# Two-layer streaming encoder: the HGRN2 chunk loop is split in two halves that run one chunk apart, its output norm goes from one per head and four chunks to one per chunk and four heads, and the forget gate's Sigmoid becomes a Tanh

## Chip, cores, metric

One Trainium2 chip, all 8 cores. Each core computes one of the 8 batch rows, with the same program and no traffic between cores. The time is the device time in microseconds of the slowest core.

## The reference, cut to what matters

Each of the two layers is a mixer, a gated MLP and a gated per-layer embedding, each with a residual. The change lies in the mixer's first branch:

```python
h = rmsnorm(x, g_mix[i])
zq, zf, zi, zog, zglu, zga, zgb = jnp.split(h @ w_in[i], SPLITS, axis=-1)
log_f = jnp.logaddexp(jnp.log(lb), jnp.log1p(-lb) + jax.nn.log_sigmoid(zf))
k_in = -jnp.expm1(log_f)
q = jax.nn.silu(zq)
o = hgrn2_recurrence(q, k_in, zi, log_f)     # 4 heads of 128
o = rmsnorm(o, hg_norm_g[i])                 # over each head's 128 channels
o = o * jax.nn.silu(zog)
y_a = o @ w_br_a[i]

def step(state, inp):                        # one chunk, one head
    cum = jnp.cumsum(gb, axis=-2)
    o_inter = einsum("tk,kv->tv", qb * exp(cum), state)
    scores = einsum("tk,sk,tsk->ts", qb, kb, decay)
    o_intra = einsum("ts,sv->tv", scores, vb)
    new_state = exp(last) * state + einsum("sk,sv->kv", kb * exp(last - cum), vb)
    return new_state, o_inter + o_intra
```

Since log_f is the logarithm of lb + (1 - lb) * sigmoid(zf), f can also be written (lb + (1 - lb) / 2) + (1 - lb) / 2 * tanh(zf / 2).

## The kernel before, in words

The sequence of 2048 is done in two halves of 1024 columns, channels on the 128 partitions, and the two layers one after the other: four passes in all, each of mixer (L443), ffn (L694) and ple (L770). Every operation is recorded in program order by small helpers (mm L276, act L280, tt L289, stt L293, ts L297, cp L305), which is why the profile shows helper lines; each engine then executes its own list strictly in that order, and waits on a semaphore where an operand or a buffer comes from another engine. A write that depends on the same engine's write before it also waits on a semaphore. Tiles of the scratch memory all show as "arena" and PSUM tiles as "ps". Weights come through five slots on GpSimd's DMA queue; a slot's next load is issued when its last matmul is done.

The mixer goes through these stages:

- **Gate stage** (L476 to L513), eight rounds, one for each head and half of the columns. A round has 32 matmuls: 8 each for f, q, V of one chunk, and the output gate. ScalarE does Sigmoid on f, Ln, a small Exp, two large Exps, then Silu on q and Silu on the output gate (result sog). VectorE does f from the sigmoid (`ts(A ...)`, L488), k = 1 - f (L489), the running sum (L491), a 4-wide copy, the subtraction of the chunk's middle value, another 4-wide copy, the products QT and KT (L503, L504) and the cast of V out of PSUM (L509), in this order. PSUM tiles are taken in turn from eight.
- **Recurrence** (L529 to L572), eight chunks of 128, all four heads together (512 columns). Per chunk: VectorE scales the state S32 into Sp32 (L534); ScalarE casts it to bf16 (Sb, L535); TensorE makes four transposes of KT (L537), which ScalarE copies to Ktok; eight matmuls for the scores; VectorE multiplies these by the causal mask in two pieces, into smT (L549, L551); TensorE makes the output per head as Vtok times smT plus Sb times QT (L555, L556) into one of four PSUM banks, a bank per head, 128 columns per chunk; four matmuls for the key-value product (L559); VectorE adds that to Sp32 and scales the sum into S32 (L560, L561).
- **Norm of the output** (L562 to L572), after chunks 3 and 7: for each head, over its bank of 512 columns, Square on ScalarE, a matmul with ones for the sum over channels, Ln and Exp on ScalarE, then on VectorE the scaling (L571) and the product with sog into og (L572).
- **Convolution branch**: GLU projections (L596, L599), a 31-tap convolution as matmuls with diagonal weights, a layer norm; then the gated merge, which reads og (L663), and the output projection.

Of the kernel before, what the change touches and what calls it, by code (L numbers as in the profile page):

```python
# [6 lines left out]
F32 = mybir.dt.float32  # L7
# [143 lines left out]
def build_nc(n_layers=DEPTH, stop=None, sub=None):  # L151
# [21 lines left out]
    with ExitStack() as es:  # L173
# [106 lines left out]
        def act(out_t, out_ap, in_t, in_ap, func, bias=None, scale=None, rd=()):  # L280
            kw = {}
            if bias is not None:
                kw["bias"] = bias
            if scale is not None:
                kw["scale"] = scale
            P.op("act", lambda e: e.activation(out=out_ap, in_=in_ap, func=func, **kw),  # L286
                 reads=[in_t] + list(rd), writes=[out_t])

        def tt(out_t, out_ap, a_t, a_ap, b_t, b_ap, op, eng="dve"):  # L289
            P.op(eng, lambda e: e.tensor_tensor(out=out_ap, in0=a_ap, in1=b_ap, op=op),  # L290
                 reads=[a_t, b_t], writes=[out_t])
# [119 lines left out]
        tt(lbt, lbt.ap[:, 0, :], lbt, lbt.ap[:, 3, :], lbt, lbt.ap[:, 0, :], ALU.mult)  # L411

        def lb_ap(l, hd):
            if l == 0:
                return lbc.ap[:, 0, hd:hd + 1], lbc.ap[:, 1, hd:hd + 1], lbc
            return lbt.ap[:, 0, hd:hd + 1], lbt.ap[:, 1, hd:hd + 1], lbt

# [25 lines left out]
        def mixer(l, hf, W):  # L443
            cvl = cv[l]
            og = [AR(hd * 2048, 2048, BF16, "og%d" % hd) for hd in range(4)]
            ucs = [AR(8192 + cc * 2048, 2048, BF16, "ucs%d" % cc) for cc in range(4)]
# [5 lines left out]
            Vtok = [AR(32768 + j * 1024, 1024, BF16, "V%d" % j) for j in range(8)]  # L452
            sog = [AR(40960 + hd * 2048, 2048, BF16, "sog%d" % hd) for hd in range(4)]
            Ktok = [AR(49152 + i * 1024, 1024, BF16, "Ktok%d" % i) for i in range(2)]
            Sb = AR(51200, 1024, BF16, "Sb")
            smT = [AR(52224 + i * 1024, 1024, BF16, "smT%d" % i) for i in range(2)]
            Sp32 = AR(54272, 2048, F32, "Sp32")
            for i in range(2):
                mset(smT[i], smT[i].ap.rearrange("p (h v) -> p h v", h=4)[64:128, :, 0:64], 0.0)
            elc = AR(56320, 128, F32, "elc")  # L460
            emc = AR(56448, 128, F32, "emc")
            mm_ = AR(56576, 128, F32, "m")
            ngm = AR(56704, 128, F32, "negm")
            tmp = [[AR(57344 + (s * 5 + i) * 2048, 2048, F32, "tmp%d_%d" % (s, i)) for i in range(5)] for s in range(2)]
            elc3 = elc.ap.rearrange("p (h c) -> p h c", h=4)
            emc3 = emc.ap.rearrange("p (h c) -> p h c", h=4)
            m3 = mm_.ap.rearrange("p (h c) -> p h c", h=4)
            ngm3 = ngm.ap.rearrange("p (h c) -> p h c", h=4)

# [6 lines left out]
            for hd in range(4):  # L476
                lb_a, oml_a, lb_t = lb_ap(l, hd)
                for t_ in range(2):
# [6 lines left out]
                    for kc in range(8):  # L485
                        mm(pq, pq.ap, wq, wqv[:, kc, hd * 128:(hd + 1) * 128], h[kc], h[kc].ap[:, sl], kc == 0, kc == 7, kc == 7)
                    act(A, A.ap, pf, pf.ap, AF.Sigmoid)
                    ts(A, A.ap, A, A.ap, oml_a, lb_a, ALU.mult, ALU.add, rd=[lb_t])  # L488
# [22 lines left out]
                    for kc in range(8):  # L511
                        mm(pz, pz.ap, wg, wgv[:, kc, hd * 128:(hd + 1) * 128], h[kc], h[kc].ap[:, sl], kc == 0, kc == 7, kc == 7)
                    act(sog[hd], sog[hd].ap[:, sl], pz, pz.ap, AF.Silu)  # L513
            wrel(W["f"])
# [8 lines left out]
            pb = ps_state["tiles"]  # L523
            ob_ = [pb[0], pb[1], pb[2], pb[3]]
            p_sc, p_kv, p_ss, p_tr = pb[4], pb[5], pb[6], pb[7]
            p_trb = p_tr.ap.bitcast(BF16)
            S3v = S32.ap.rearrange("p (h v) -> p h v", h=4)
            Sp3v = Sp32.ap.rearrange("p (h v) -> p h v", h=4)
            for c in range(8):  # L529
                cs = slice(c * 128, (c + 1) * 128)  # L530
                pos = c % 4
                kt = Ktok[c % 2]
                sm = smT[c % 2]
                tt(Sp32, Sp3v, S32, S3v, emc, emc3[:, :, c:c + 1].to_broadcast([128, 4, 128]), ALU.mult)  # L534
                act(Sb, Sb.ap, Sp32, Sp32.ap, AF.Copy)  # L535
                for hd in range(4):
# [16 lines left out]
                for hd in range(4):  # L553
                    hs = slice(hd * 128, (hd + 1) * 128)
                    mm(ob_[hd], ob_[hd].ap[:, pos * 128:(pos + 1) * 128], Vtok[c], Vtok[c].ap[:, hs], sm, sm.ap[:, hs], True, False, False)  # L555
                    mm(ob_[hd], ob_[hd].ap[:, pos * 128:(pos + 1) * 128], Sb, Sb.ap[:, hs], QT[hd], QT[hd].ap[:, cs], False, True, True)  # L556
                for hd in range(4):
                    hs = slice(hd * 128, (hd + 1) * 128)
                    mm(p_kv, p_kv.ap[:, hs], kt, kt.ap[:, hs], Vtok[c], Vtok[c].ap[:, hs], True, True, hd == 3)  # L559
                tt(Sp32, Sp32.ap, p_kv, p_kv.ap, Sp32, Sp32.ap, ALU.add)  # L560
                tt(S32, S3v, Sp32, Sp3v, elc, elc3[:, :, c:c + 1].to_broadcast([128, 4, 128]), ALU.mult)  # L561
                if pos == 3:  # L562
                    t_ = c // 4
                    sl = slice(t_ * 512, (t_ + 1) * 512)
                    for hd in range(4):
                        osq, osd, ot32 = osq_[hd % 2], osd_[hd % 2], ot32_[hd % 2]
                        act(osq, osq.ap, ob_[hd], ob_[hd].ap, AF.Square)
                        mm(p_ss, p_ss.ap, ones, ones.ap, osq, osq.ap, True, True, True)
                        act(osd, osd.ap, p_ss, p_ss.ap, AF.Ln, bias=EPS, scale=1.0 / 128)
                        act(osd, osd.ap, osd, osd.ap, AF.Exp, scale=-0.5)  # L570
                        stt(ot32, ot32.ap, ob_[hd], ob_[hd].ap, cvl.ap[:, C_HGN:C_HGN + 1], osd, osd.ap, ALU.mult, ALU.mult, rd=[cvl])  # L571
                        tt(og[hd], og[hd].ap[:, sl], ot32, ot32.ap, sog[hd], sog[hd].ap[:, sl], ALU.mult)  # L572

# [72 lines left out]
            for ob in range(2):  # L646
# [4 lines left out]
                for oi in range(4):  # L651
# [8 lines left out]
                    for t_ in range(2):  # L660
                        sl = slice(t_ * 512, (t_ + 1) * 512)
                        for kc in range(4):
                            mm(pC, pC.ap[:, sl], wbr, brav[:, kc, os_], og[kc], og[kc].ap[:, sl], kc == 0, kc == 3, kc == 3)  # L663
                    act(sa, sa.ap, pA, pA.ap, AF.Sigmoid)
# [248 lines left out]
```

How the kernel before makes its waits and increments, by code:

```python
    def _wait(self, eng, deps):  # L59
        for k, v in deps.items():
            if self.seen[eng].get(k, 0) >= v:
                continue
            self.seen[eng][k] = v
            sem = self.sem[k] if isinstance(k, str) else k
            self.q[eng].append(lambda e, sem=sem, v=v: e.wait_ge(sem, v))
# [23 lines left out]
    def op(self, eng, fn, reads=(), writes=(), inc=True):  # L89
        self._wait(eng, self._deps(eng, reads, writes))
        if inc:
            self.cnt[eng] += 1
            c = self.cnt[eng]
            sem = self.sem[eng]
            self.q[eng].append(lambda e, fn=fn, sem=sem: fn(e).then_inc(sem, 1))
        else:
            c = self.cnt[eng] + 1
            self.q[eng].append(fn)
        for t in reads:
            if t.r.get(eng, 0) < c:
                t.r[eng] = c
        for t in writes:
            t.w = (eng, c)
            t.r = {}
# [1 line left out]
    def dma(self, eng, fn, out_t=None, in_t=None, sem_t=None):  # L106
        reads = [in_t] if in_t is not None else []
        writes = [out_t] if out_t is not None else []
        self._wait(eng, self._deps(eng, reads, writes))
        st = out_t if out_t is not None else sem_t
        if st.dsem is None:
            st.dsem = self.new_sem()
        st.dcnt += 16
        sem, v = st.dsem, st.dcnt
        self.q[eng].append(lambda e, fn=fn, sem=sem: fn(e).then_inc(sem, 16))
        if out_t is not None:
            out_t.w = (sem, v)
            out_t.r = {}
        if in_t is not None:
            in_t.r[sem] = v
```

## Time and profile before

| | |
|---|---|
| time before, median of 2 runs | 3288.91 us (3217.06 and 3360.77) |
| profiled execution, its time | 3217.33 us |
| its span, slowest core (core 0) | 3215.7 us |
| spans of the 8 cores | 3197.3 to 3215.7 us |
| TensorE matmul busy | 2412.5 us (75%) |
| VectorE busy | 1549.0 us (48%) |
| ScalarE busy | 1165.9 us (36%) |
| table loads of ScalarE | 145, 186.0 us |

The profiled execution is one run, and its time is the slowest core's span plus about 2 us around it. Busy shares are averages over the whole span; a stage can be bound by an engine whose share over all is low. In the rows below a line number is that of the helper or of the statement, "x12" means that twelve like instructions are merged into one row, and the bracket tells how long the engine was idle before the row and what released it.

### The profile page before, as it was taken

The page shows a single profiled execution, that of the slowest core. Times are in us where ns is not written, and L with a number is a line of the kernel's source. Part 1 is how long each engine was busy: PE and PEld are TensorE (multiplying, and loading weights), DVE is VectorE, ACT ScalarE, POOL GpSimd, SP SyncE. Part 2 cuts the span into 40 slices and gives each one's busy share as a digit, 9 for nine tenths or more (in the row PEclk, how much of TensorE's full clock was granted, in tenths as well). Part 3 has the DMA queues.
Part 4 walks back from the last instruction along what each step waited for, and adds up shares of the span by engine and source line. Part 5 has one row for each costly group of instructions (what it writes and reads, how often), then busy time and mean ns, then how long its engine had stood idle before and what let it go on. Part 6 is the DMA issues. An engine that isn't in the chain of part 4 may idle for free.

```text
span 3215.7 us, 30503 instructions; the slowest of 8 cores (3197.3 to 3215.7 us)
## 1 busy us (share of the span) xinstructions
PE 2412.5 (75%) x10328; PEld 1052.8 (33%) x10528; DVE 1549.0 (48%) x2409; ACT 1165.9 (36%) x1435; POOL 147.1 (5%) x169
## 2 busy tenths in 40 slices
PE   4667888778756798878674878887857488978785
PEld 1233333333223343333232333332323233433332
DVE  3544346643554435662555433665245543366624
ACT  2632325521552413550264141454035414145402
POOL 0000000010000000000000000000000000000000
PEclk9868989998867898999895999898978588989897
DMA  8301243244231043334402106232540310523341
GB/s 179 53 5 22 40 66 53 36 55 66 48 53 27 1 64 59 54 49 60 75 11 42 27 7 98 38 51 37 79 105 1 53 27 1 92 40 51 47 67 53
DMA packets 173224, 160.00 MB, mean 50 GB/s; under 512 B 3600, under 2 KB 165776, under 8 KB 173072
## 3 DMA queue, kind: packets, MB, share of 16 engines
q0 software_dynamic: 165584, 140.55, 29.6%
q1 hardware_dynamic: 7488, 17.49, 1.7%
q8 instruction: 87, 1.43, 0.2%
q14 instruction: 65, 0.53, 0.1%
HBM read 290.18 MB, written 8.39 MB: 93 GB/s over the span
## 4 chain that ended last, share of the span: by engine, by line
PE 44%; DVE 19%; ACT 18%; issue 13%; DMA 4%; DVEq 1%; ACTq 0%; SPq 0%; another core or an unknown queue 0%; POOLq 0%
PE ps L277 44%; ACT arena L286 14%; DVE arena L290 7%; DVE arena L294 6%; ACT L286 4%; DVE h_sb L294 3%; DMA outT<-arena 1%; DVE arena L491 1%; DVE arena L299 1%; DMA ws_sb<-w_br_a 1%; DMA ws_sb<-w_br_b 1%; DMA x_sb<-xT 1%; DVE S L290 1%; DVE arena L302 1%; DVEq L65 0%
## 5 line engine op out<-in xcount | busy, mean ns | idle before, releaser
L277 PE MATMUL ps<-h_sb,ws_sb 128*128 128x512 bf16 x5514 | 1341.0, 397 | 212.9 <-ACT arena L286 162.5
L277 PEld LDWEIGHTS ps<-h_sb,ws_sb 128*128 128x128 bf16 x5632 | 562.0, 101 | 973.9 <-issue 383.5
L286 ACT ACTIVATE arena<-ps 128x1024 bf16<-128x1024 f32 (+4 forms) x500 | 409.6, 827 | 796.5 <-PE ps L277 444.3
L277 PE MATMUL ps<-arena,ws_sb 128*128 128x512 bf16 x2512 | 583.4, 386 | 78.4 <-DVE arena L290 42.9
L294 DVE SCALAR_TENSOR_TENSOR arena<-arena,cv_sb 128x1024 f32<-128x1024 bf16 x352 | 432.3, 1280 | 142.2 <-ACT arena L286 142.2
L277 PE MATMUL ps<-arena 128*128 128x512 bf16 (+3 forms) x1612 | 317.7, 347 | 112.4 <-DVE arena L290 58.4
L290 DVE TENSOR_TENSOR arena<-arena 128x512 f32<-128x512 f32 (+2 forms) x320 | 279.2, 888 | 213.2 <-ACT arena L286 200.2
L277 PEld LDWEIGHTS ps<-arena,ws_sb 128*128 128x128 bf16 x2560 | 252.8, 99 | 392.9 <-issue 103.8
L286 ACT ACTIVATE arena<-ps,cv_sb 128x1024 f32<-128x1024 f32 (+1 forms) x240 | 256.3, 1068 | 326.5 <-PE ps L277 326.4
L277 PE MATMUL ps<-arena,ones 128*128 128x512 bf16 x312 | 136.9, 532 | 304.7 <-ACT arena L286 190.9
L286 ACT ACTIVATE arena<-arena 128x512 f32<-128x512 f32 (+3 forms) x388 | 259.6, 691 | 203.6 <-DVE arena L290 133.3
L286 ACT ACTIVATE arena<-x_sb 128x512 bf16<-128x512 f32 x128 | 75.6, 622 | 546.6 <-PE ps L277 354.8
L290 DVE TENSOR_TENSOR arena<-arena,ps 128x1024 f32<-128x1024 f32 x96 | 116.9, 1221 | 288.3 <-PE ps L277 206.4
L277 PEld LDWEIGHTS ps<-arena 128*128 128x128 bf16 x1632 | 167.1, 112 | 257.6 <-issue 127.2
L286 ACT ACT_TABLE_LOAD x145 | 186.0, 1283 | 147.9 <-PE ps L277 96.8
L290 DVE TENSOR_TENSOR x_sb<-ps,x_sb 128x1024 f32<-128x1024 f32 x64 | 78.4, 1224 | 331.3 <-PE ps L277 331.3
L277 PEld LDWEIGHTS ps<-arena,ones 128*128 128x128 bf16 x320 | 33.4, 106 | 400.5 <-issue 395.8
L299 DVE TENSOR_SCALAR arena<-ident,cv_sb 128x128 bf16<-128x128 bf16 x496 | 125.6, 254 | 80.2 <-PE ps L277 27.4
L294 DVE SCALAR_TENSOR_TENSOR h_sb<-x_sb,cv_sb,arena 128x512 bf16<-128x512 f32 x192 | 129.3, 746 | 68.8 <-ACT arena L286 68.8
L294 DVE SCALAR_TENSOR_TENSOR arena<-ps,cv_sb,arena 128x512 f32<-128x512 f32 (+1 forms) x64 | 48.0, 751 | 122.1 <-ACT arena L286 122.1
L306 DVE COPY stash<-arena 128x2 bf16<-128x2 bf16 x88 | 16.7, 190 | 147.3 <-ACT arena L286 147.3
L338 POOL DMA_DIRECT2D ws_sb<-w_up x48 | 42.1, 876 | 879.3 <-PE ps L277 878.9
(42 smaller groups left out, 605.7 us busy)
## 6 DMA issues: line engine op xcount, KB each, us to landing
ws_sb<-w_in POOLq DMA_DIRECT2D x40, 1024.0 KB, 12.2
ws_sb<-w_up POOLq DMA_DIRECT2D x40, 1024.0 KB, 9.8
ws_sb<-w_down POOLq DMA_DIRECT2D x32, 704.0 KB, 7.3
x_sb<-xT SPq DMA_DIRECT2D x16, 512.0 KB, 25.9
ws_sb<-w_out POOLq DMA_DIRECT2D x8, 1024.0 KB, 14.0
ws_sb<-w_ple_gate POOLq DMA_DIRECT2D x8, 1024.0 KB, 11.1
outT<-arena SPq DMA_DIRECT2D x32, 256.0 KB, 2.4
ws_sb<-w_br_a POOLq DMA_DIRECT2D x8, 512.0 KB, 11.7
```

The lines of the kernel that those rows point to most:

```text
L277: P.op("pe", lambda e: e.matmul(out_ap, l_ap, r_ap, start=start, stop=stop), reads=[l_t, r_t], writes=[out_t], inc=inc)
L286: P.op("act", lambda e: e.activation(out=out_ap, in_=in_ap, func=func, **kw), reads=[in_t] + list(rd), writes=[out_t])
L290: P.op(eng, lambda e: e.tensor_tensor(out=out_ap, in0=a_ap, in1=b_ap, op=op), reads=[a_t, b_t], writes=[out_t])
L294: P.op("dve", lambda e: e.scalar_tensor_tensor(out=out_ap, in0=a_ap, scalar=scalar, in1=b_ap, op0=op0, op1=op1), reads=[a_t, b_t] + list(r ...
L299: P.op(eng, lambda e: e.tensor_scalar(out=out_ap, in0=a_ap, scalar1=s1, scalar2=None, op0=op0), reads=[a_t] + list(rd), writes=[out_t])
L302: P.op(eng, lambda e: e.tensor_scalar(out=out_ap, in0=a_ap, scalar1=s1, scalar2=s2, op0=op0, op1=op1), reads=[a_t] + list(rd), writes=[out_t])
L306: P.op(eng, lambda e: e.tensor_copy(out=out_ap, in_=in_ap), reads=[in_t], writes=[out_t])
L338: return e.dma_start(out=sap[:, 0:k * ncol].rearrange("p (k n) -> p k n", k=k), in_=src[l, :, c0:c0 + ncol].rearrange("(k p) n -> p k n", ...
L491: P.op("dve", lambda e, C=C, B=B: e.tensor_tensor_scan(out=C.ap, data0=smask.ap, data1=B.ap, initial=0.0, op0=ALU.mult, op1=ALU.add), read ...
```

## The change

- In the gate stage, Sigmoid(f) becomes Tanh(f / 2), with the two constants of the following multiply-add prepared once at the start (lbs). The output gate's Silu writes into one tile sogX, ordered by chunk, then head.
- The chunk loop is split into hg_pre(c) (transposes, Ktok, scores, mask, key-value product) and hg_rec(c) (state, output, norm). hg_pre(c + 1) is recorded ahead of hg_rec(c). Scores, key-value product, Sb and the output have two buffers each; the output of one chunk, four heads side by side, takes one PSUM bank.
- hg_rec updates the state ahead of the output's matmuls, and normalises the chunk's output at its end, all four heads in one set of operations: 8 norms per pass of 512 columns each, as before, but one after each chunk.
- Ktok, Sb, smT, Sp32 and small tiles lie at other addresses; og is one tile.

```diff
@@ -410,10 +416,13 @@
         tt(lbt, lbt.ap[:, 1, :], lbt, lbt.ap[:, 2, :], lbt, lbt.ap[:, 0, :], ALU.mult)
         tt(lbt, lbt.ap[:, 0, :], lbt, lbt.ap[:, 3, :], lbt, lbt.ap[:, 0, :], ALU.mult)
 
+        ts(lbs, lbs.ap[:, 0, 0, :], lbc, lbc.ap[:, 1, :], 0.5, None, ALU.mult)
+        tt(lbs, lbs.ap[:, 0, 1, :], lbs, lbs.ap[:, 0, 0, :], lbc, lbc.ap[:, 0, :], ALU.add)
+        ts(lbs, lbs.ap[:, 1, 0, :], lbt, lbt.ap[:, 1, :], 0.5, None, ALU.mult)
+        tt(lbs, lbs.ap[:, 1, 1, :], lbs, lbs.ap[:, 1, 0, :], lbt, lbt.ap[:, 0, :], ALU.add)
+
         def lb_ap(l, hd):
-            if l == 0:
-                return lbc.ap[:, 0, hd:hd + 1], lbc.ap[:, 1, hd:hd + 1], lbc
-            return lbt.ap[:, 0, hd:hd + 1], lbt.ap[:, 1, hd:hd + 1], lbt
+            return lbs.ap[:, l, 1, hd:hd + 1], lbs.ap[:, l, 0, hd:hd + 1], lbs
 
         NSCR = 57344
 
...
@@ -442,7 +451,8 @@
 
         def mixer(l, hf, W):
             cvl = cv[l]
-            og = [AR(hd * 2048, 2048, BF16, "og%d" % hd) for hd in range(4)]
+            og_all = AR(0, 8192, BF16, "og")
+            ogv = og_all.ap.rearrange("p (h t) -> p h t", h=4)
             ucs = [AR(8192 + cc * 2048, 2048, BF16, "ucs%d" % cc) for cc in range(4)]
...
@@ -450,22 +460,18 @@
             QT = [AR(16384 + hd * 2048, 2048, BF16, "QT%d" % hd) for hd in range(4)]
             KT = [AR(24576 + hd * 2048, 2048, BF16, "KT%d" % hd) for hd in range(4)]
             Vtok = [AR(32768 + j * 1024, 1024, BF16, "V%d" % j) for j in range(8)]
-            sog = [AR(40960 + hd * 2048, 2048, BF16, "sog%d" % hd) for hd in range(4)]
+            sogX = AR(40960, 8192, BF16, "sogX")
+            sogv = sogX.ap.rearrange("p (c h t) -> p c h t", c=8, h=4)
             Ktok = [AR(49152 + i * 1024, 1024, BF16, "Ktok%d" % i) for i in range(2)]
-            Sb = AR(51200, 1024, BF16, "Sb")
-            smT = [AR(52224 + i * 1024, 1024, BF16, "smT%d" % i) for i in range(2)]
-            Sp32 = AR(54272, 2048, F32, "Sp32")
+            Sb2 = [AR(51200 + i * 1024, 1024, BF16, "Sb%d" % i) for i in range(2)]
+            smT = [AR(53248 + i * 1024, 1024, BF16, "smT%d" % i) for i in range(2)]
+            Sp32 = AR(55296, 2048, F32, "Sp32")
             for i in range(2):
                 mset(smT[i], smT[i].ap.rearrange("p (h v) -> p h v", h=4)[64:128, :, 0:64], 0.0)
-            elc = AR(56320, 128, F32, "elc")
-            emc = AR(56448, 128, F32, "emc")
...
             tmp = [[AR(57344 + (s * 5 + i) * 2048, 2048, F32, "tmp%d_%d" % (s, i)) for i in range(5)] for s in range(2)]
@@ -484,7 +490,7 @@
                     pq = ps()
                     for kc in range(8):
                         mm(pq, pq.ap, wq, wqv[:, kc, hd * 128:(hd + 1) * 128], h[kc], h[kc].ap[:, sl], kc == 0, kc == 7, kc == 7)
-                    act(A, A.ap, pf, pf.ap, AF.Sigmoid)
+                    act(A, A.ap, pf, pf.ap, AF.Tanh, scale=0.5)
                     ts(A, A.ap, A, A.ap, oml_a, lb_a, ALU.mult, ALU.add, rd=[lb_t])
                     ts(G, G.ap, A, A.ap, -1.0, 1.0, ALU.mult, ALU.add)
                     act(B, B.ap, A, A.ap, AF.Ln)
...
@@ -510,7 +516,7 @@
                     pz = ps()
                     for kc in range(8):
                         mm(pz, pz.ap, wg, wgv[:, kc, hd * 128:(hd + 1) * 128], h[kc], h[kc].ap[:, sl], kc == 0, kc == 7, kc == 7)
-                    act(sog[hd], sog[hd].ap[:, sl], pz, pz.ap, AF.Silu)
+                    act(sogX, sogv[:, t_ * 4:(t_ + 1) * 4, hd, :], pz, pz.ap.rearrange("p (c t) -> p c t", c=4), AF.Silu)
...
@@ -521,18 +527,17 @@
             ps_state["mode"] = None
             ps_mode("single")
             pb = ps_state["tiles"]
-            ob_ = [pb[0], pb[1], pb[2], pb[3]]
-            p_sc, p_kv, p_ss, p_tr = pb[4], pb[5], pb[6], pb[7]
+            p_o = [pb[0], pb[1]]
+            p_scs = [pb[2], pb[3]]
+            p_kvs = [pb[4], pb[5]]
+            p_ss, p_tr = pb[6], pb[7]
             p_trb = p_tr.ap.bitcast(BF16)
             S3v = S32.ap.rearrange("p (h v) -> p h v", h=4)
             Sp3v = Sp32.ap.rearrange("p (h v) -> p h v", h=4)
-            for c in range(8):
+
+            def hg_pre(c):
                 cs = slice(c * 128, (c + 1) * 128)
-                pos = c % 4
-                kt = Ktok[c % 2]
-                sm = smT[c % 2]
-                tt(Sp32, Sp3v, S32, S3v, emc, emc3[:, :, c:c + 1].to_broadcast([128, 4, 128]), ALU.mult)
-                act(Sb, Sb.ap, Sp32, Sp32.ap, AF.Copy)
+                kt, sm, p_sc, p_kv = Ktok[c % 2], smT[c % 2], p_scs[c % 2], p_kvs[c % 2]
                 for hd in range(4):
                     P.op("pe", lambda e, hd=hd, cs=cs: e.transpose(p_trb[:, hd * 128:(hd + 1) * 128], KT[hd].ap[:, cs], ident.ap),
                          reads=[KT[hd], ident], writes=[p_tr], inc=(hd == 3))
@@ -552,24 +557,32 @@
                    mask, mask.ap[0:64, 0:64].unsqueeze(1).to_broadcast([64, 4, 64]), ALU.mult)
                 for hd in range(4):
                     hs = slice(hd * 128, (hd + 1) * 128)
-                    mm(ob_[hd], ob_[hd].ap[:, pos * 128:(pos + 1) * 128], Vtok[c], Vtok[c].ap[:, hs], sm, sm.ap[:, hs], True, False, False)
-                    mm(ob_[hd], ob_[hd].ap[:, pos * 128:(pos + 1) * 128], Sb, Sb.ap[:, hs], QT[hd], QT[hd].ap[:, cs], False, True, True)
+                    mm(p_kv, p_kv.ap[:, hs], kt, kt.ap[:, hs], Vtok[c], Vtok[c].ap[:, hs], True, True, hd == 3)
+
+            def hg_rec(c):
+                cs = slice(c * 128, (c + 1) * 128)
+                sm, p_kv, po, Sb = smT[c % 2], p_kvs[c % 2], p_o[c % 2], Sb2[c % 2]
+                tt(Sp32, Sp3v, S32, S3v, emc, emc3[:, :, c:c + 1].to_broadcast([128, 4, 128]), ALU.mult)
+                act(Sb, Sb.ap, Sp32, Sp32.ap, AF.Copy)
+                tt(S32, S32.ap, p_kv, p_kv.ap, Sp32, Sp32.ap, ALU.add)
+                tt(S32, S3v, S32, S3v, elc, elc3[:, :, c:c + 1].to_broadcast([128, 4, 128]), ALU.mult)
                 for hd in range(4):
                     hs = slice(hd * 128, (hd + 1) * 128)
-                    mm(p_kv, p_kv.ap[:, hs], kt, kt.ap[:, hs], Vtok[c], Vtok[c].ap[:, hs], True, True, hd == 3)
-                tt(Sp32, Sp32.ap, p_kv, p_kv.ap, Sp32, Sp32.ap, ALU.add)
-                tt(S32, S3v, Sp32, Sp3v, elc, elc3[:, :, c:c + 1].to_broadcast([128, 4, 128]), ALU.mult)
-                if pos == 3:
-                    t_ = c // 4
-                    sl = slice(t_ * 512, (t_ + 1) * 512)
-                    for hd in range(4):
-                        osq, osd, ot32 = osq_[hd % 2], osd_[hd % 2], ot32_[hd % 2]
-                        act(osq, osq.ap, ob_[hd], ob_[hd].ap, AF.Square)
-                        mm(p_ss, p_ss.ap, ones, ones.ap, osq, osq.ap, True, True, True)
-                        act(osd, osd.ap, p_ss, p_ss.ap, AF.Ln, bias=EPS, scale=1.0 / 128)
-                        act(osd, osd.ap, osd, osd.ap, AF.Exp, scale=-0.5)
-                        stt(ot32, ot32.ap, ob_[hd], ob_[hd].ap, cvl.ap[:, C_HGN:C_HGN + 1], osd, osd.ap, ALU.mult, ALU.mult, rd=[cvl])
-                        tt(og[hd], og[hd].ap[:, sl], ot32, ot32.ap, sog[hd], sog[hd].ap[:, sl], ALU.mult)
+                    mm(po, po.ap[:, hs], Vtok[c], Vtok[c].ap[:, hs], sm, sm.ap[:, hs], True, False, False)
+                    mm(po, po.ap[:, hs], Sb, Sb.ap[:, hs], QT[hd], QT[hd].ap[:, cs], False, True, hd == 3)
+                osq, osd, ot32 = osq_[c % 2], osd_[c % 2], ot32_[c % 2]
+                act(osq, osq.ap, po, po.ap, AF.Square)
+                mm(p_ss, p_ss.ap, ones, ones.ap, osq, osq.ap, True, True, True)
+                act(osd, osd.ap, p_ss, p_ss.ap, AF.Ln, bias=EPS, scale=1.0 / 128)
+                act(osd, osd.ap, osd, osd.ap, AF.Exp, scale=-0.5)
+                stt(ot32, ot32.ap, po, po.ap, cvl.ap[:, C_HGN:C_HGN + 1], osd, osd.ap, ALU.mult, ALU.mult, rd=[cvl])
+                tt(og_all, ogv[:, :, cs], ot32, ot32.ap.rearrange("p (h t) -> p h t", h=4), sogX, sogv[:, c, :, :], ALU.mult)
+
+            hg_pre(0)
+            for c in range(8):
+                if c + 1 < 8:
+                    hg_pre(c + 1)
+                hg_rec(c)
 
             if sub == 'hgrn':
                 return
...
@@ -660,7 +673,7 @@
                     for t_ in range(2):
                         sl = slice(t_ * 512, (t_ + 1) * 512)
                         for kc in range(4):
-                            mm(pC, pC.ap[:, sl], wbr, brav[:, kc, os_], og[kc], og[kc].ap[:, sl], kc == 0, kc == 3, kc == 3)
+                            mm(pC, pC.ap[:, sl], wbr, brav[:, kc, os_], og_all, ogv[:, kc, sl], kc == 0, kc == 3, kc == 3)
                     act(sa, sa.ap, pA, pA.ap, AF.Sigmoid)
                     tt(t1, t1.ap, sa, sa.ap, pC, pC.ap, ALU.mult)
                     pB, pD = ps2(), ps2()
```

## Rows read from the trace of the kernel before

**Rows 1.** Span and mean granted TensorE clock, by core.

```profile
core 0: 3215.7 us, clock 0.866
```

**Rows 2.** Busy time by stretch: start:end, length, engines (instructions), granted clock, DMA share, GB/s.

```profile
840.00:928.00 88.00, 60.31 (x250) 25.16 (x254) 42.11 (x75) 60.11 (x80) 3.46 (x4) 0.89 0.27 40
928.00:987.00 59.00, 29.23 (x196) 21.09 (x199) 33.63 (x57) 22.88 (x39) 0.74 (x1) 0.50 0.09 13
```

**Rows 3.** Chain of waits through one gate round: start us, length us, engine.

```profile
82.99 1.28 ACT L286
84.28 0.61 ACT arena L286
84.98 0.56 DVE arena L302
85.61 1.28 ACT L286
86.90 0.64 ACT arena L286
...
91.24 1.28 ACT L286
92.54 1.08 ACT arena L286 x2
93.64 1.28 ACT L286
```

**Rows 4.** Timeline of VectorE in that round: start, length, instruction [idle before <-releaser].

```profile
82.58 1.29 DVE L290 TENSOR_TENSOR arena<-arena 128x512 bf16<-128x512 f32 x2 [2.26 <-ACT arena L286]
83.79 0.68 DVE L306 CAST arena<-ps 128x512 bf16<-128x512 f32 x1
```

**Rows 5.** Timeline: TensorE between gate stage and recurrence, second pass.

```profile
927.44 0.48 PE L537 MATMUL ps<-ident,arena 128*128 128x128 bf16 x3 [15.69 <-ACT arena L286]
```

**Rows 6.** Timeline of chunks 0 to 2 of the recurrence, first pass.

```profile
149.88 0.94 DVE L290 TENSOR_TENSOR arena<-ps,mask 128x256 bf16<-128x256 f32 x2 [0.71 <-PE ps L277]
...
154.20 0.69 DVE L290 TENSOR_TENSOR arena<-S,arena 128x512 f32<-128x512 f32 x1
154.80 0.94 DVE L290 TENSOR_TENSOR arena<-ps,mask 128x256 bf16<-128x256 f32 x2
155.09 0.63 ACT L286 ACTIVATE arena<-arena 128x512 bf16<-128x512 f32 x1 [4.72 <-DVE arena L290]
...
155.89 1.46 PE L277 MATMUL ps<-arena 128*128 128x128 bf16 x12 [1.71 <-DVE arena L290]
...
157.14 0.63 PE L537 MATMUL ps<-ident,arena 128*128 128x128 bf16 x4
...
157.52 0.69 DVE L290 TENSOR_TENSOR arena<-ps,arena 128x512 f32<-128x512 f32 x1 [1.78 <-PE ps L277]
157.56 1.53 PE L277 MATMUL ps<-arena 128*128 128x64 bf16 x8
...
159.11 0.69 DVE L290 TENSOR_TENSOR arena<-S,arena 128x512 f32<-128x512 f32 x1
```

**Rows 7.** Timeline of the norm after chunk 3, and the last norm's matmul.

```profile
167.69 1.28 ACT L286 ACT_TABLE_LOAD   x1 [0.88 <-PE ps L277]
...
170.21 0.58 ACT L286 ACTIVATE arena<-ps 128x512 bf16<-128x512 f32 x1
...
170.93 0.58 PE L277 MATMUL ps<-arena,ones 128*128 128x512 bf16 x1 [3.75 <-ACT arena L286]
171.61 0.60 ACT L286 ACTIVATE arena<-ps 128x512 f32<-128x512 f32 x1 [0.83 <-PE ps L277]
...
173.03 0.75 DVE L294 SCALAR_TENSOR_TENSOR arena<-ps,cv_sb,arena 128x512 f32<-128x512 f32 x1 [1.08 <-ACT arena L286]
...
173.89 0.69 DVE L290 TENSOR_TENSOR arena<-arena 128x512 bf16<-128x512 f32 x1
...
179.87 0.69 DVE L290 TENSOR_TENSOR arena<-S,arena 128x512 f32<-128x512 f32 x1
...
205.55 0.59 PE L277 MATMUL ps<-arena,ones 128*128 128x512 bf16 x1 [2.10 <-ACT arena L286]
```

More of the change, by code:

```diff
@@ L187, in build_nc @@
         lbc_sb = es.enter_context(nc.sbuf_tensor("lbc", [128, 2, 4], F32))
+        hsm_sb = es.enter_context(nc.sbuf_tensor("hsm", [128, 3, 32], F32))
+        lbs_sb = es.enter_context(nc.sbuf_tensor("lbs", [128, 2, 2, 4], F32))
         pss = [es.enter_context(nc.psum_tensor("ps%d" % i, [128, 1024], F32)) for i in range(4)]
@@ L204, in build_nc @@
         lbc = Tl(lbc_sb[:], "lbc")
+        elc = Tl(hsm_sb[:, 0, :], "elc")
+        emc = Tl(hsm_sb[:, 1, :], "emc")
+        mm_ = Tl(hsm_sb[:, 2, :], "m")
+        lbs = Tl(lbs_sb[:], "lbs")
         ps_live = []
@@ L452, in mixer @@
             Vtok = [AR(32768 + j * 1024, 1024, BF16, "V%d" % j) for j in range(8)]
-            sog = [AR(40960 + hd * 2048, 2048, BF16, "sog%d" % hd) for hd in range(4)]
+            sogX = AR(40960, 8192, BF16, "sogX")
+            sogv = sogX.ap.rearrange("p (c h t) -> p c h t", c=8, h=4)
             Ktok = [AR(49152 + i * 1024, 1024, BF16, "Ktok%d" % i) for i in range(2)]
-            Sb = AR(51200, 1024, BF16, "Sb")
-            smT = [AR(52224 + i * 1024, 1024, BF16, "smT%d" % i) for i in range(2)]
-            Sp32 = AR(54272, 2048, F32, "Sp32")
+            Sb2 = [AR(51200 + i * 1024, 1024, BF16, "Sb%d" % i) for i in range(2)]
+            smT = [AR(53248 + i * 1024, 1024, BF16, "smT%d" % i) for i in range(2)]
+            Sp32 = AR(55296, 2048, F32, "Sp32")
             for i in range(2):
                 mset(smT[i], smT[i].ap.rearrange("p (h v) -> p h v", h=4)[64:128, :, 0:64], 0.0)
-            elc = AR(56320, 128, F32, "elc")
-            emc = AR(56448, 128, F32, "emc")
-            mm_ = AR(56576, 128, F32, "m")
-            ngm = AR(56704, 128, F32, "negm")
             tmp = [[AR(57344 + (s * 5 + i) * 2048, 2048, F32, "tmp%d_%d" % (s, i)) for i in range(5)] for s in range(2)]
@@ L467, in mixer @@
             m3 = mm_.ap.rearrange("p (h c) -> p h c", h=4)
-            ngm3 = ngm.ap.rearrange("p (h c) -> p h c", h=4)
             if hf == 0:
```

## The prediction, made before the changed kernel was run

> **What bounds the kernel now.** I read the list of cores first: the slowest core spans 3215.7 us at a mean granted clock of 0.866 [rows 1], and the profiled execution took 3217.33 us. The sum below is made against that run. It lies next to the lower of the two runs shown; their median, 3288.91, is only the middle between 3217.06 and 3360.77, so my figure is for a run like the profiled one.
>
> The change touches two stages that every one of the four passes has, so I cut a pass into stretches [rows 2]. The gate stage takes some 88 us, TensorE busy 60 and ScalarE 60; the recurrence 59 us, with no engine over 34 us busy. Neither is bound by one engine's work; both by a chain of hand-overs. The chain of waits shows which.
>
> In the gate stage a round takes 93.64 - 82.99 = 10.65 us and never leaves ScalarE for long [rows 3]: a table load (rows "ACT L286" without a tile, 1.28 us), Sigmoid 0.61, VectorE's multiply-add, a second load, Ln, the scan on VectorE, the Exps, a third load, two Silus, and round again. TensorE runs ahead as far as its eight PSUM buffers let it, and after its last projection stood idle for 15.69 us until the gates were through [rows 5]. So each microsecond taken from this chain counts. TensorE's 60.31 us over the stretch [rows 2] are 7.5 us per round, and become the bound only below that.
>
> In the recurrence a chunk takes 159.11 - 154.20 = 4.91 us [rows 6]: state scaled, both mask products, hand-over to TensorE, twelve matmuls in 1.46, and VectorE, idle for 1.78, adds the key-value product. After four chunks the norms of four heads follow, so that the next state scaling comes at 179.87. The first of the pass starts 0.69 + 0.70 ahead of the mask products at 149.88, near 148.49; four chunks with their norms thus take 31.4 us, or 7.85 per chunk. The granted clock of this stretch is 0.50, the 1.2 GHz level [rows 2].
>
> **The split chunk loop, its period.** In hg_rec the state update no longer waits for TensorE, since the key-value product is a chunk old: the 1.78 us of idle goes. But what is late next is the norm, which now sits in every chunk, and it is queued: VectorE executes in order, and ahead of the mask products of chunk c + 2 and the state scaling of chunk c + 1 stand the two norm operations of chunk c, which wait for ScalarE's Exp. So the next chunk cannot begin before this chunk's norm has ended. From the start of one state scaling:
> - to the cast Sb: 155.09 - 154.20 = 0.89; the cast 0.63 [rows 6]; hand-over to TensorE 170.93 - (170.21 + 0.58) = 0.14 [rows 7];
> - the first output matmul doesn't need Sb, seven of eight are left: twelve took 1.46 and their reader started 157.52 - 155.89 = 1.63 after their start [rows 6]; seven at 0.12 and 0.17 to the reader are 1.02. Square starts at 2.68;
> - Square, matmul with ones, Ln, Exp, up to the scaling on VectorE: 173.03 - 170.21 = 2.82; its successor starts 0.86 later [rows 7]. That is 6.36;
> - the next independent VectorE operation starts about 0.61 after a start of that length [rows 7]: 179.87, against a product that began at 179.26 by the same spacing; 6.97. The two mask products, 0.94 less 0.09 of overlap [rows 6], come first: 0.85.
>
> Together 7.82 us per chunk, against 7.85 before. The removed wait is paid back by seven exposed norms: before, four norms cost 31.4 - 4 x 4.91 = 11.8 us, one table load among them, as they overlapped each other; now each norm of 512 columns is exposed from end to end. TensorE's part of a chunk, transposes 0.63, scores 1.53, key-value 0.49, output 0.98 and the sum 0.58 [rows 6, 7], is 4.2 us and fits under the chain; so does the Ktok copy on ScalarE, which stands behind Exp and ahead of the next cast.
>
> **Its beginning and end.** hg_pre(1) is recorded ahead of hg_rec(0). After the first mask products (149.88) TensorE must do the key-value product 0.49, the transposes (0.42 to the first score) and the scores 1.53 before the second mask products, at 152.33; the first state scaling comes 0.85 later, at 153.18 instead of 148.49. Then six periods (46.92), one table load ahead of the first Ln (1.29 [rows 7]; it existed before too), and a last period without mask products (6.97) put the last state scaling at 208.36, and the last matmul with ones at 208.36 + 2.68 + 0.60 + 0.14 = 211.78. Before, that matmul started at 205.55 [rows 7], and the GLU matmuls follow it in both kernels. So the recurrence becomes 6.2 us longer per pass, 24.9 us in four. Bounds: if the eight output matmuls with alternating operands take as long as twelve, 0.6 more per period; if they and the sum run shorter at a higher clock than 0.50, 0.4 less. Over 28 periods that is +17 and -11 us. I take 7.82, since the rows are of these very operations at the clock of the stretch.
>
> **Tanh.** An activation of this size took 0.61 for Sigmoid and 0.64 for Ln [rows 3], so Tanh itself costs nothing new. What can change is the table loads. The trace has no Tanh. From the rows: Ln and Exp share a table, Silu and Sigmoid don't, Silu and Ln don't. Three cases follow.
> (a) Tanh is in Silu's table. The load at 82.99 goes, but only part of it comes back. VectorE is late next: the products QT and KT start at 82.58 and 0.61 later, the cast of V at 83.79 [rows 4], so the multiply-add can't start before 84.39, where it started at 84.98 [rows 3]. Gain 0.59 per round, in seven rounds of a pass, and 1.29 in one round of the first pass where weights came late: 27 x 0.59 + 1.29 = 17.2 us. Sum: 3217.3 + 24.9 - 17.2 = 3225.
> (b) Tanh is in the table of Ln and Exp. Then the load after the multiply-add goes, which nothing covers, and in a pass's first round Sigmoid's own too, as the input norm has left the table of Ln and Exp in place: 9 x 1.29 in each pass, 46.4 us. Sum: 3196.
> (c) Tanh is in neither: three loads as before. Sum: 3242.
> The row gives a switch as 84.28 - 82.99 = 1.29 us from the end of one activation to the start of the next. The Trainium skill (ScalarE: Activation LUTs, "What ACT_TABLE_LOAD costs") counts a drain in and has some 2.66 us for each switch; by that the 36 loads of (b) would save 96 us, an estimate, and the trace disagrees with it.
> I take (a) as likeliest: two of Tanh's neighbours in the queue are Silus, and the gain needs only that one pair.
>
> Small parts at nothing: four 4-wide operations at the start (VectorE idle until the input has come), the reordered sogX and og (same element counts; a slower strided Silu of 0.1 us would be 3 us in all), the new addresses.
>
> **The rivals.**
> 1. Case (c), slower than before: Tanh's table holds neither neighbour, and the recurrence's 24.9 us stand alone: 3242. It decides as soon as the gate round keeps three loads. For it: of three pairs seen in the rows only Ln and Exp share. The Trainium skill (ScalarE: Activation LUTs, "Table sets: the hidden batching unit") lists tanh beside exp and beside sigmoid; no row here shows it, and Silu's table is the open point.
> 2. Case (b): 3196. Against it: Ln and Exp must then bring a third function of weight.
> 3. The overlap works as meant: if the norm did not hold up VectorE's queue, a chunk would cost VectorE's own work, 0.94 + 3 x 0.69 + 0.75 + 0.69 = 4.45 and gaps, say 4.9 us, and 28 periods would give back some 80 us: 3225 - 80 = 3145. Against it: the queues are strictly in order and the scaling's input comes from this chunk's Exp.
> 4. Each chunk needs its own table load ahead of Ln, 1.29 x 28 = 36 us more: 3261 with (a), 3278 with (c). Against it: Ln at 171.61 follows Square and Exp without a load [rows 7].
>
> **How the numbers follow.** (a) 0.50, (c) 0.30, (b) 0.10, rival 3 0.04, rival 4 0.06. Predicted 3225. (a) with the bounds of the period gives 3214 to 3242, (c) 3231 to 3259, (b) 3185 to 3213. 3198 to 3260 leaves out rivals 3 and 4 and the ends of the others. Some 2% (64 us) is what a measurement of this kernel can tell from no change: 3153 and 3281. Faster by more 0.05, within 0.88, slower by more 0.07.
>
> **What would show it.** In the profile after: state scalings 7.8 us apart with VectorE waiting some 3 us for ScalarE ahead of each norm scaling; the last sum of a pass about 6 us later, counted from the end of the gates; two loads per gate round and a round of 10.06 us in case (a), 9.36 in (b), 10.65 in (c); 117, 109 or 145 loads in all. A period under 7.4 us, a load in every chunk, or a clock above 0.50 in the recurrence would make me wrong.

## The result and the profile after

The changed kernel took 3228.86 us (median of 43 runs) and the kernel before 3218.82 (median of 42, the two shown ahead of the prediction among them); the ratio, from undisturbed runs alone, as are the medians of spans below, is 1.0035, interval 1.0024 to 1.0046. So the change costs 11 us, 8 to 15 by the interval: a small loss, but one that the interval tells from nothing. The profiled execution took 3227.19 us, 9.9 more than that of before.

First the page's row for the table loads, then the chain of waits through one gate round of the first pass, to be set beside [rows 3] (start us, length us, engine; "ACT L292" without a tile is a table load).

```profile
L292 ACT ACT_TABLE_LOAD x117 | 150.1, 1283 | 168.3 <-PE ps L283 94.8
```

```profile
86.50 1.28 ACT L292
87.79 0.61 ACT arena L292
...
88.49 0.10 DVE arena L296
...
89.70 0.68 DVE arena L312
90.39 0.47 DVE arena L308
...
90.92 1.28 ACT L292
92.21 0.64 ACT arena L292
...
96.55 1.28 ACT L292
```

The round is 96.55 - 86.50 = 10.05 us, and the chain has changed its course: after the first Silu it leaves ScalarE for VectorE's two products and the cast of V (L312), and only behind these comes the multiply-add (L308). The timeline of ScalarE in the same round shows the two Silus and Tanh as three activations in one row with no load between them, and the idle time ahead of the second load grown from 0.73 to 1.55 us. First the load's row in the timeline of before, then the three rows after:

```profile
85.61 1.28 ACT L286 ACT_TABLE_LOAD   x1 [0.73 <-DVE arena L302]
```

```profile
86.50 1.28 ACT L292 ACT_TABLE_LOAD   x1
87.79 1.57 ACT L292 ACTIVATE arena<-ps 128x512 f32<-128x512 f32 x3
90.92 1.28 ACT L292 ACT_TABLE_LOAD   x1 [1.55 <-DVE arena L308]
```

The recurrence after, beside [rows 6, 7]: timeline of one chunk of the first pass, all engines but the weight loads.

```profile
162.15 0.67 DVE L296 TENSOR_TENSOR arena<-S,hsm 128x512 f32<-128x512 f32 x1
162.92 0.63 ACT L292 ACTIVATE arena<-arena 128x512 bf16<-128x512 f32 x1 [2.71 <-DVE arena L296]
162.93 0.69 DVE L296 TENSOR_TENSOR S<-ps,arena 128x512 f32<-128x512 f32 x1
163.69 0.91 PE L283 MATMUL ps<-arena 128*128 128x128 bf16 x7 [2.54 <-ACT arena L292]
163.73 0.69 DVE L296 TENSOR_TENSOR S<-S,hsm 128x512 f32<-128x512 f32 x1
164.70 0.60 ACT L292 ACTIVATE arena<-ps 128x512 bf16<-128x512 f32 x1 [1.15 <-PE ps L283]
165.44 0.58 PE L283 MATMUL ps<-arena,ones 128*128 128x512 bf16 x1 [0.84 <-ACT arena L292]
165.82 0.63 PE L542 MATMUL ps<-ident,arena 128*128 128x128 bf16 x4
166.12 0.60 ACT L292 ACTIVATE arena<-ps 128x512 f32<-128x512 f32 x1 [0.83 <-PE ps L283]
166.25 1.53 PE L283 MATMUL ps<-arena 128*128 128x64 bf16 x8
166.81 0.63 ACT L292 ACTIVATE arena<-arena 128x512 f32<-128x512 f32 x1
...
167.54 0.75 DVE L300 SCALAR_TENSOR_TENSOR arena<-ps,cv_sb,arena 128x512 f32<-128x512 f32 x1 [3.12 <-ACT arena L292]
...
168.40 0.69 DVE L296 TENSOR_TENSOR arena<-arena 128x512 bf16<-128x512 f32 x1
169.00 0.94 DVE L296 TENSOR_TENSOR arena<-ps,mask 128x256 bf16<-128x256 f32 x2
169.87 0.68 DVE L296 TENSOR_TENSOR arena<-S,hsm 128x512 f32<-128x512 f32 x1
```

State scaling to state scaling is 169.87 - 162.15 = 7.72 us. The state update (162.93, 163.73) no longer waits for TensorE; the 1.78 us of idle ahead of it are gone. In their place VectorE stands 3.12 us ahead of the norm's scaling at 167.54, with the next mask products behind it in its list, although TensorE had the scores ready at 166.25 + 1.53 = 167.78, 1.2 us before the products start. The stretches answer to [rows 2] (start:end, length, TensorE, its weight loads, VectorE, ScalarE and GpSimd busy, granted clock, DMA share, GB/s):

```profile
848.00:927.00 79.00, 56.72 (x247) 24.25 (x246) 39.40 (x70) 47.19 (x70) 3.39 (x4) 0.88 0.33 46
927.00:988.00 61.00, 29.09 (x188) 18.98 (x187) 32.17 (x54) 22.94 (x38) 0.74 (x1) 0.50 0.07 11
```

To see where the time came from, I cut each profiled execution, on each of its eight cores, at two instructions that every kernel has in each pass: the gate stage's first running sum and the recurrence's last sum over channels. Means of eight cores, us:

| kernel | gate stage and recurrence, 4 passes | all between them and behind | span |
|---|---|---|---|
| before | 566.1 | 2581.7 | 3205.3 |
| after | 570.3 | 2591.1 | 3217.8 |

(The difference to the span is what comes before the first running sum, 57.5 and 56.4.) Of the 12.5 us between the mean spans only 4.2 lie in the two stages that were changed; in the slowest cores, shown by the rows, it is 3.6: the gate rounds gave back 17.9, the recurrence took 20.7, and between the last running sum and the first mask products the third and fourth pass lost some 0.4 each.

The rest lies outside the two stages, and the recorded spans of many runs tell how much of it comes again. The mean span of the eight cores has its median at 3205.6 us in 31 runs of the kernel before and at 3216.2 in 34 of the changed one: 10.6 us apart. Less the 4.2 us of the two stages, and with the 1.1 of the earlier start put back, that is 7.5; with the second trace of the changed kernel, taken further below (stages 570.9, start 57.2), it is 6.1. So some 6 to 7 of the 9.4 us belong to the kernel, an estimate from these figures.

### The profile page after: what moved, and what is told of

Read it like the earlier page. It is cut to its first block, busy times and chain, and to the rows that moved or that the text cites. A ratio compares the mean times of both kernels' runs of the same rounds, so it can differ in the third digit from the quotient of the medians.

```text
span 3225.7 us, 30610 instructions; the slowest of 8 cores (3208.8 to 3225.7 us)
## 1 busy us (share of the span) xinstructions
PE 2435.8 (76%) x10528; PEld 1049.9 (33%) x10528; DVE 1545.2 (48%) x2413; ACT 1131.2 (35%) x1407; POOL 147.0 (5%) x169
## 4 chain that ended last, share of the span: by engine, by line
PE 47%; DVE 19%; ACT 17%; issue 13%; DMA 4%; DVEq 0%; ACTq 0%; SPq 0%; another core or an unknown queue 0%; POOLq 0%
PE ps L283 47%; ACT arena L292 14%; DVE arena L296 7%; DVE arena L300 6%; ACT L292 3%; DVE h_sb L300 3%; DMA outT<-arena 1%; DVE arena L305 1%; DMA ws_sb<-w_br_b 1%; DMA ws_sb<-w_br_a 1%; DMA x_sb<-xT 1%; DVE arena L497 1%; DVE arena L312 1%; DVEq L65 0%; ACTq L65 0%
## 5 line engine op out<-in xcount | busy, mean ns | idle before, releaser
L292 ACT ACTIVATE arena<-ps 128x1024 bf16<-128x1024 f32 (+4 forms) x500 | 407.6, 829 | 844.5 <-PE ps L283 479.7
L283 PE MATMUL ps<-arena 128*128 128x512 bf16 (+2 forms) x1632 | 326.4, 349 | 154.9 <-ACT arena L292 101.3
L292 ACT ACTIVATE arena<-ps,cv_sb 128x1024 f32<-128x1024 f32 (+1 forms) x240 | 256.5, 1069 | 330.1 <-PE ps L283 330.1
L296 DVE TENSOR_TENSOR arena<-arena 128x1024 bf16<-128x1024 f32 (+2 forms) x288 | 257.3, 911 | 210.2 <-ACT arena L292 200.8
L292 ACT ACTIVATE arena<-arena 128x512 f32<-128x512 f32 (+2 forms) x356 | 253.1, 734 | 118.7 <-DVE arena L296 104.3
L292 ACT ACTIVATE arena<-x_sb 128x512 bf16<-128x512 f32 x128 | 75.6, 623 | 549.4 <-PE ps L283 358.5
L312 DVE COPY stash<-arena 128x2 bf16<-128x2 bf16 x88 | 15.8, 180 | 148.6 <-ACT arena L292 148.6
## 6 DMA issues: line engine op xcount, KB each, us to landing
ws_sb<-w_in POOLq DMA_DIRECT2D x40, 1024.0 KB, 12.5
```

The costliest lines, as they stand in the source:

```text
L283: P.op("pe", lambda e: e.matmul(out_ap, l_ap, r_ap, start=start, stop=stop), reads=[l_t, r_t], writes=[out_t], inc=inc)
L312: P.op(eng, lambda e: e.tensor_copy(out=out_ap, in_=in_ap), reads=[in_t], writes=[out_t])
```

## The experiments

Ten runs were made, each with the kernel before beside it. Ratios are to the kernel before. "Stages" is the first column of the table above.

**Each part alone.** The kernel before with Tanh only, and the changed kernel with Sigmoid put back:

```diff
-                    act(A, A.ap, pf, pf.ap, AF.Sigmoid)
+                    act(A, A.ap, pf, pf.ap, AF.Tanh, scale=0.5)
```

> The kernel before with nothing but Tanh(f / 2) and its two constants. Theory (Tanh lies in Silu's table; of the freed 1.29 us per gate round VectorE's V cast, queued ahead of the multiply-add, keeps 0.70): 117 table loads, a gate round of 10.06 us, four passes 17 us shorter, ratio to before 0.995. Rival (the loads are not on the path, the gain seen in the change's gate stage comes with its other tile layout): round 10.65, ratio 1.000.

Measured: ratio 0.9951 (0.9907 to 0.9996), 117 loads, round 10.05 us, stages 548.3. The loads go with Tanh and nothing else; the rival is out.

> The changed kernel with Sigmoid and its old constants put back. Theory (the split chunk loop lengthens the recurrence by 5 to 6 us per pass and nothing else): 145 loads, gate round 10.65, state scalings 7.72 us apart, four passes 21 to 25 us longer than before, ratio 1.0065 to 1.0080. Rival (the extra time of the change lies outside the two stages, and the loop is neutral): ratio under 1.003.

Measured: ratio 1.0083 (1.0066 to 1.0100), 145 loads, round 10.65, 7.71 us per chunk, stages 586.5, which is 20.4 more than before and just under the 21 to 25 expected. The ratio lies just above its range: it stands for some 27 us, more than the two stages show, so "nothing else" did not hold. Outside them it measured 2587.2, 5.5 more than before. The two parts multiply to 0.9951 x 1.0083 = 1.0034, the change's own ratio: it is a gain of 5 in 1000 and a loss of 8 put together.

**What sets 7.72 us.** Only the place of two VectorE operations is changed:

```diff
                 tt(S32, S3v, S32, S3v, elc, ...)
+                if c > 0:
+                    hg_fin(c - 1)        # the norm's stt and tt of chunk c - 1
...
-                stt(ot32, ot32.ap, po, po.ap, ...)
-                tt(og_all, ogv[:, :, cs], ot32, ...)
```

> The changed kernel with the two VectorE operations of chunk c's norm recorded behind the state update of chunk c + 1. Theory (the period of 7.72 us is set by VectorE's queue, in which the norm stands ahead of the next mask products and state scaling): these no longer wait for Exp; late next is TensorE's queue, in which the scores of chunk c + 2 stand behind chunk c's sum over channels: 2.55 + 0.74 + 0.38 + 1.96 + 0.17 + 0.86 = 6.66 us per chunk, some 25 us less in four passes, ratio to before 0.996. Rival (the period is the work that a chunk's norm adds on ScalarE and VectorE, in whatever order): 7.7 us per chunk, ratio 1.0035.

Measured: 6.59 us per chunk, ratio 0.9910 (0.9895 to 0.9925), stages 529.5. The timeline of the first pass shows both halves of the theory, VectorE waiting for TensorE now, and the scores behind the sum over channels:

```profile
166.47 0.58 PE L283 MATMUL ps<-arena,ones 128*128 128x512 bf16 x1 [0.84 <-ACT arena L292]
166.85 0.63 PE L542 MATMUL ps<-ident,arena 128*128 128x128 bf16 x4
...
167.27 1.53 PE L283 MATMUL ps<-arena 128*128 128x64 bf16 x8
...
168.91 0.95 DVE L296 TENSOR_TENSOR arena<-ps,mask 128x256 bf16<-128x256 f32 x2 [2.00 <-PE ps L283]
```

The same instructions in another order are 1.12 us per chunk faster; the rival, that the norm's work is the period, is out. The total was missed: 41 us less in the stages against 25 expected. I had counted only the middle chunks. The first period (8.99 us with its table load in the change) is 6.59 as well, as the norm's operations that wait behind that load no longer hold up the next chunk, and the last, which has no mask products, fell from 6.85 to 3.64.

**The whole order.** TensorE's list is changed too (shown as it differs from the late norm, cut):

```diff
+                if c + 2 < 8:
+                    hg_tr(c + 2)         # transposes, Ktok, scores
                 for hd in range(4):
                     ...                  # output matmuls of chunk c
+                if c + 2 < 8:
+                    hg_mask(c + 2)
+                    hg_kv(c + 2)         # key-value product
                 act(osq, osq.ap, po, po.ap, AF.Square)
```

> As fin_late, and the transposes and scores of chunk c + 2 recorded ahead of chunk c's output matmuls, its mask products behind the norm of chunk c - 1. Theory: nothing that VectorE executes waits for a result of the same chunk any more, so VectorE's own work is the period: 0.78 + 0.80 + 0.61 + 0.86 + 0.61 + 0.87 = 4.53 us, 22 us less per pass than in the change, 87 in four: ratio to before 0.976. Rival (work, not order): ratio 1.0035. A third reading (TensorE at its lower clock becomes the bound, with transposes 0.43, scores 1.53, output 0.98, key-value 0.49 and the sum 0.58 and hand-overs): 5 us or more per chunk, ratio 0.980 or more.

Measured: 4.51 us per chunk from the third on (the first two state scalings of the pass are 3.42 and 5.96 us ahead of the next), ratio 0.9749 (0.9733 to 0.9765), stages 480.7, 89.6 less than in the change. VectorE's timeline of one chunk shows no wait for another engine:

```profile
161.71 0.67 DVE L296 TENSOR_TENSOR arena<-S,hsm 128x512 f32<-128x512 f32 x1
...
162.48 0.69 DVE L296 TENSOR_TENSOR S<-ps,arena 128x512 f32<-128x512 f32 x1
...
163.28 0.69 DVE L296 TENSOR_TENSOR S<-S,hsm 128x512 f32<-128x512 f32 x1
163.89 0.74 DVE L300 SCALAR_TENSOR_TENSOR arena<-ps,cv_sb,arena 128x512 f32<-128x512 f32 x1
...
164.74 0.69 DVE L296 TENSOR_TENSOR arena<-arena 128x512 bf16<-128x512 f32 x1
...
165.35 0.94 DVE L296 TENSOR_TENSOR arena<-ps,mask 128x256 bf16<-128x256 f32 x2
...
166.21 0.67 DVE L296 TENSOR_TENSOR arena<-S,hsm 128x512 f32<-128x512 f32 x1
```

So the 7.72 us were queue order throughout: 3.2 us of waiting on top of 4.5 of VectorE's own work, small steps between dependent operations included. TensorE, at a granted clock of 0.50 here too, is not the bound at this period.

**The split without the norm.** The norm's six operations are left out and the raw output is multiplied by the gate:

```diff
-                act(osq, ...); mm(p_ss, ...); act(osd, ... Ln); act(osd, ... Exp); stt(ot32, ...)
+                tt(og_all, ogv[:, :, cs], po, po.ap..., sogX, sogv[:, c, :, :], ALU.mult)
```

> The changed kernel with the output norm left out (no Square, sum, Ln, Exp and scaling; the raw output is multiplied by the gate). Theory (what the norm leaves behind in the split loop is TensorE's queue: the scores of chunk c + 2 come behind the output of chunk c): output matmuls end 2.45 us after the state scaling, transposes and scores take 1.96, hand-over 0.17 and mask products 0.86 come behind: 5.4 us per chunk, more than the 4.92 of the loop before, which had no norm in those chunks either. So the split in this order would gain nothing even if the norm were free; ratio to before 0.98 or less, as the norm's own time goes. Rival (the split itself saves the 1.78 us wait and only the norm takes it back): 3.2 to 4 us per chunk.

Measured: 5.24 us per chunk, ratio 0.9727 (0.9672 to 0.9782). The two state scalings, and between them the mask products, which wait for the scores (in the row at 167.14, with the key-value product behind them):

```profile
164.41 0.67 DVE L296 TENSOR_TENSOR arena<-S,hsm 128x512 f32<-128x512 f32 x1
...
166.01 0.91 PE L283 MATMUL ps<-arena 128*128 128x128 bf16 x7 [1.93 <-ACT arena L292]
166.71 0.63 PE L542 MATMUL ps<-ident,arena 128*128 128x128 bf16 x4
...
167.14 2.18 PE L283 MATMUL ps<-arena 128*128 128x64 bf16 x13
...
168.78 0.95 DVE L296 TENSOR_TENSOR arena<-ps,mask 128x256 bf16<-128x256 f32 x2 [1.06 <-PE ps L283]
169.65 0.67 DVE L296 TENSOR_TENSOR arena<-S,hsm 128x512 f32<-128x512 f32 x1
```

Even with a norm that costs nothing, the split in the change's order is slower per chunk than the loop before was (4.91 [rows 6]). The removed wait of 1.78 us had a second taker beside the norm: hg_pre(c + 1) is ahead of hg_rec(c) in the listing, but hg_pre(c + 2) is still behind hg_rec(c)'s output matmuls, and those wait for this chunk's state.

**What keeps the rest of the freed load.** V's matmuls and its cast are recorded earlier, and then KT ahead of QT as well (cut; the matmuls are not shown):

```diff
                     ts(G, G.ap, A, A.ap, -1.0, 1.0, ALU.mult, ALU.add)
+                    cp(Vtok[j], Vtok[j].ap, pv, pv.ap)
...
-                    tt(QT[hd], ...)
                     tt(KT[hd], ...)
+                    tt(QT[hd], ...)
```

> The changed kernel with V's matmuls recorded ahead of the output gate's part and its cast on VectorE right behind k = 1 - f, while ScalarE loads a table and does Ln. Theory (VectorE's queue keeps 0.70 us of each freed load: QT, KT and the cast stand ahead of the multiply-add): the cast leaves, 0.59 us less per round, 9.47 us, 16 us less in four passes, ratio to before 0.9985. Rival (ScalarE's own chain is the round): 10.06 us, ratio 1.0035.

Measured: round 9.46 to 9.47, ratio 1.0000 (0.9984 to 1.0015), stages 547.8. The round is as expected. In the first pass V's weights come late, and with its cast at the front the first running sum starts at 63.7 instead of 56.4; the stages are 22.5 us shorter, so that 15 of the 16 us expected are left. The ratio gives 11 us less than the change, 6 to 16 by its interval.

> As cast_early, and the product KT, which doesn't need Silu(q), recorded ahead of QT. Theory: the multiply-add follows Tanh at once, 0.82 us less per round than in the change, 9.24 us, 23 us less in four passes, ratio to before 0.9965. Rival: 10.06 us, ratio 1.0035. If TensorE (7.5 us per round at the granted clock) or its PSUM buffers set the round by then, it stays above 9.24.

Measured: round 9.23, ratio 0.9957 (0.9925 to 0.9988), stages 537.0. The multiply-add now follows Tanh directly, and ScalarE's idle time ahead of the load is back at 0.73 us (second pass):

```profile
874.45 1.58 ACT L292 ACTIVATE arena<-ps 128x512 f32<-128x512 f32 x3
876.75 1.28 ACT L292 ACT_TABLE_LOAD   x1 [0.73 <-DVE arena L308]
```

Both steps fall on VectorE's queue to a hundredth of a microsecond; ScalarE's chain alone as the bound of the 10.05 us round is out.

**Both orders together**, run twice; the first run gave no interval.

> order_full and cast_kt_early together. Theory (both stages are bound by what is queued ahead in VectorE's and TensorE's lists, and the two gains add): 87 and 23 us less than the change, 3119 us, ratio to before 0.969. Rival (a gain in one stage is given back in the next, by late weights or a lower clock): ratio above 0.975.

Measured: 9.23 per round and 4.51 per chunk, stages 447.4, lowest time 3107.59, no ratio.

> The combined kernel once more, for an interval: its stages measured 4.51 us per chunk and 9.23 per gate round. Theory (the gains add): ratio to before 0.967 to 0.970. Rival: 0.975 or more.

Measured: ratio 0.9649 (0.9612 to 0.9686), stages 447.2, median 3113.8 of 6 runs. The ratio is a little under the range of the theory, whose lower end lies in the interval. In the stages the gains add to the tenth: 89.6 and 33.3 us alone, 122.9 in the first run together. This kernel beats both, by 3.5% over the kernel before.

**The time outside the two stages.**

> The changed kernel once more, unchanged, for the share of its extra time that lies outside the gate stage and the recurrence (9.4 us in the mean of eight cores, 2591.1 against 2581.7). If that is a property of the kernel, 2589 us or more outside again; if it varies from execution to execution with the granted clock, another value between 2580 and 2595. The two stages themselves: 570 us in both cases; ratio 1.0035.

Measured: ratio 1.0021 (0.9992 to 1.0050), stages 570.9, outside 2588.8. The second column of that table for all kernels but the one without the norm:

| before | after | after again | Tanh alone | split alone | late norm | full order | cast early | both early | both orders | again |
|---|---|---|---|---|---|---|---|---|---|---|
| 2581.7 | 2591.1 | 2588.8 | 2592.1 | 2587.2 | 2591.4 | 2583.4 | 2590.0 | 2589.8 | 2589.1 | 2591.0 |

The second trace of the changed kernel, 2588.8, lies between the two readings. In the table the value does not go with the split loop: Tanh alone, whose loop is the old one, has the highest, and the full order one of the lowest. But single traces mislead here. The profiled execution of Tanh alone has a mean span of 3198.0, 6 us over the median of its five runs (3192.2), at a mean granted clock of 0.863 against their 0.867; with the median, some 2586 would stand outside, an estimate. The execution of before, 3205.3, is typical of its kernel (median 3205.6), and the two of the change, 3217.8 and 3216.9, are 1 to 2 us over theirs (3216.2). So some 2 to 3 of the 9.4 us are a matter of the execution, and some 6 to 7 come with the kernel; Tanh alone and the split alone both have a part of them. What in the kernel makes the unchanged stages longer stays open.

## Why the prediction was right or wrong

- **Gate stage**: forecast 117 loads, round 10.06, 17.2 us gained; measured 117, 10.05 and 17.9. Tanh alone shows the cause. The two moves of the cast and KT give back 0.82 us per round: the 0.70 of the load that VectorE's queue had kept, and 0.12 more, as the three activations in one row take 1.58 where Silu, Silu and Sigmoid took 1.08 + 0.61 [rows 3]. Rival 1 leaned on the Trainium skill (ScalarE: Activation LUTs, "Table sets: the hidden batching unit"), which lists tanh beside exp and beside sigmoid; no run here shows those two pairs. The row of three activations without a load shows that here it is also in the table loaded for Silu.
- **Period of the loop**: forecast 7.82, measured 7.72. The hand-over of the state's cast was 0.77 after the scaling, not 0.89, and the seven matmuls with their reader 1.01 as forecast.
- **Beginning and end**: forecast 6.2 us more per pass, measured 5.0 to 5.5 from the first mask products to the last sum. Second mask products came 2.22 behind the first instead of 2.45; six periods were 0.6 shorter, the last 0.1. All four passes: 20.7 instead of 24.9.
- **"The removed wait is paid back by seven exposed norms"** was incomplete. The norm is one of two takers; without it the period is 5.24, still above 4.91. And **rival 3's price**, that without the norm in VectorE's queue a chunk costs some 4.9 us, was wrong as a mechanism: with just that removed it is 6.59, since TensorE's queue is late next. The 4.9 (measured 4.51) need both queues reordered.
- **The time of the whole**: forecast 3225, measured 3228.86, ratio 1.0035 where the terms gave 7.7 / 3217.3 = 1.0024, the lower end of the interval. The stages gave 4.2 instead of 7.7. The step that failed is the silent one, that everything outside the two stages stays as it is: it was put at nothing without a reason. There the profiled executions differ by 9.4 us, of which some 6 to 7 come with the kernel, more than the two stages' whole effect. That the sum came within 4 us is luck in part: the stages' terms were 3.5 us too high, and the missing term is larger and of the other sign.
- **The base**: a second step that failed is the level that the figure stands against. Beside the median shown, 3288.91, a time of 3225 is a gain of 2%, and a loss was measured. The prediction said that this median was only the middle of two runs and added its terms to the profiled execution, 3217.33; 42 runs have their median at 3218.82. Against that level it forecast a small loss, and a small loss was measured.
- Rivals 2 (Tanh with Ln and Exp) and 4 (a load in each chunk) did not come: 117 loads.

## What to carry to other kernels

When a loop is software-pipelined on engines that execute in order, write down each engine's list and ask of every instruction what it waits for and what stands behind it: a step that is "one iteration ahead" in the listing helps only if it is ahead of the first instruction that waits for this iteration. Batching a norm per chunk puts its whole chain of hand-overs into every iteration unless its last operations are recorded one iteration later. And a table load saved on ScalarE is worth what the other engine's queue lets through, here 0.60 of 1.29 us until two independent operations were moved.

## What the runs showed of the hardware

- Silu and Tanh run one behind the other without a table load (three activations in 1.57 us); a load between Silu and Sigmoid took 1.28 us [rows 3].
- The recurrence stays at a granted clock of 0.50 (1.2 GHz) before, after and in the full order, and at 4.51 us per chunk TensorE at that clock still isn't its bound.
- Between the cores of one execution the time outside the two stages differs by 18 us (2581.7 to 2600.1 in the change's profiled execution), with the same instructions, while that in the two stages differs by 3 us. A change of a few microseconds is read from stages or from the medians of many runs, not from one pair of spans.
